# Two modulation blocks beside the first projection, multiplied by VectorE in pieces

### Which function is being tuned?

```python
def adaln(cond, w, b):
    m = jax.nn.silu(cond) @ w + b          # w: 2048 x 12288 per layer
    return [t[:, None, :] for t in jnp.split(m, 6, axis=-1)]
...
    shm_p, scm_p, gm_p, shf_p, scf_p, gf_p = adaln(ctx_cond, w_ada[layer], b_ada[layer])
    hp = rmsnorm(yp, g_pre_mix[layer]) * (1 + scm_p) + shm_p
    hs = rmsnorm(ys, g_pre_mix[layer]) * (1 + scm_s) + shm_s
    if layer % 2 == 0:
        op, ... = att_mixer_ctx(hp, w_att_in[li], w_att_out[li], sink_b[li])
        os_ = att_mixer_lat(hs, w_att_in[li], w_att_out[li], ...)
    ...
    yp = yp + gm_p * rmsnorm(op, g_post_mix[layer])
    hp = rmsnorm(yp, g_pre_ffn[layer]) * (1 + scf_p) + shf_p
    yp = yp + gf_p * rmsnorm(ffn(hp, w_ff1[layer], w_ff2[layer]), g_post_ffn[layer])
```

### Which lines change?

Blocks 12 and 13 of layer 0 become direct blocks (D), one ending in the second quarter of the first projection and one in the last; their pieces lie in columns 1024 to 2047 of `gate`. Those columns belong to the gate blocks 10 and 11, which are therefore made later, in the output projection, and `gate_of` waits for the gate block of its own column block. The number of A tiles beside the first projection goes from 40 (8 of them in the quarters 0 and 3 each, 12 in 1 and 2) to 32 (8, 12, 8, 4). A second picking matrix `pick_att` is written at the start, and the store of the last block of the projection stands ahead of `flush("att_in_3")`.

```diff
-ADA = [(0, b, "cols") for b in (0, 4, 1, 5, 2, 6)] + [(0, 8, "gate"), (0, 3, "cols"), (0, 7, "cols")]
-ADA += [(0, b, "gate") for b in range(9, 12)] + [(0, b, "cols") for b in range(12, 20)]
+ADA = [(0, b, "cols") for b in (0, 4, 1, 5, 2, 6)] + [(0, 8, "gate")]
+ADA += [(0, b, "cols") for b in (12, 3, 7)] + [(0, 9, "gate")] + [(0, b, "cols") for b in range(13, 19)]
+ADA += [(0, 10, "gate"), (0, 11, "gate"), (0, 19, "cols")]
...
-    ("att_in_1", "att_in", "MAAMAAMAMAAMAMAAMAMAM"),
-    ("att_in_2", "att_in", "MAAMAAMAMAAMAMAAMAMAM"),
-    ("att_in_3", "att_in", "MAMAMAAMAMAAMAMMM"),
+    ("att_in_1", "att_in", "MAAMAAMAMAAMAMAAMAMAMD"),
+    ("att_in_2", "att_in", "MMAMAMAAMAAMAAMMM"),
+    ("att_in_3", "att_in", "MAMAMAMAMMMDMM"),
...
+        pick_att = R[:, 14336:14336 + NG * 32].rearrange("p (g k) -> p g k", g=NG)
...
         def direct_home(b):
+            if DIRECT[b][0] in ("att_in_1", "att_in_3"):
+                return "gate"
...
+                lanes = pick_att if DIRECT[b][0] in ("att_in_1", "att_in_3") else pick
...
-                    mm = nc.tensor.matmul(ps[4][32 * g:32 * g + 32, :], pick[:, g, :], direct_sums[:, g, :],
+                    mm = nc.tensor.matmul(ps[4][32 * g:32 * g + 32, :], lanes[:, g, :], direct_sums[:, g, :],
...
-                    pe.wait_ge(ada_fin, ada_index(0, 9) + 1)
+                    pe.wait_ge(ada_fin, ada_index(0, 8) + 1)
...
-                    if m - 1 in ADA_AT:
+                    if m - 1 in ADA_AT and m != m0("att_out"):
                         ada_store(ADA_AT[m - 1])
...
-                col = 11 if T4.s.tiles == 4 else 20 + T4.blk
+                col = (8 if T4.s.tiles == 4 else 20) + T4.blk
...
+            picks(pick_att)
             ada_rows_out(0)
...
                 section(f"att_in_{q}")
+            ada_store(ADA_AT[m0("att_out") - 1])
             flush("att_in_3")
```

More of the change, by code:

```diff
@@ L529, in piece @@
                         sp.wait_ge(scanned, KC)
-                    elif direct_home(b) == "gate":
+                    elif DIRECT[b][0] == "ff2_0" and direct_home(b) == "gate":
                         sp.wait_ge(x_ready, 4)
-                    else:
+                    elif DIRECT[b][0] == "ff2_0":
                         sp.wait_ge(lo_ready, 2 * (m0("ff2_0") + 33) + 2)
@@ L1812, in _, with picks @@
             OP_SECTIONS = ("att_out", "ff2_0", "rec_out", "ff2_1")
+            def picks(to):
+                steps(V.memset(to[:, :, :], 0.0))
+                for g in range(NG):
+                    V.memset(to[:, g, g:NG + g + 1:NG], 1.0)
             V.memset(bias_rows[:, :], 0.0)
@@ L1867, in _ @@
             section("att_out")
-            steps(V.memset(pick[:, :, :], 0.0))
-            for g in range(NG):
-                V.memset(pick[:, g, g:NG + g + 1:NG], 1.0)
+            picks(pick)
             closing("att_out", 1, "ff1_0", 4 * KC)
```

### What does the profiler show before the change?

The page is one execution under the profiler, slowest core; times in us unless marked ns, Lnnn a source line. Parts: engine busy times, 40 slices in busy tenths (PEclk is TensorE's granted clock), DMA queues, the critical chain, the costliest instruction groups (busy, mean ns, idle before and its releaser), DMA issues.

```text
span 2407.2 us, 30523 instructions
## 1 busy us (share of the span) xinstructions
PE 2321.1 (96%) x12055; PEld 1825.2 (76%) x12055; DVE 1594.7 (66%) x2218; ACT 1054.3 (44%) x1404; POOL 82.3 (3%) x139
## 2 busy tenths in 40 slices
PE   6999999999999999999999999899999999999997
PEld 2766666678888887777777777777888888888886
DVE  3455754477777777778677668876787755555555
ACT  2422333343434344445444357844444444545443
POOL 2000000000000000000000011100000000000000
PEclk8999999999999999999999999999999999999999
DMA  8899887967686868777876967656777655555653
GB/s 299 307 335 333 311 307 266 330 242 278 219 293 225 284 212 296 263 253 277 305 260 208 323 214 259 206 175 223 261 222 226 202 185 184 197 190 183 207 194 104
DMA packets 306622, 593.21 MB, mean 246 GB/s; under 512 B 21520, under 2 KB 21776, under 8 KB 306224
## 3 DMA queue, kind: packets, MB, share of 16 engines
q1 hardware_dynamic: 300528, 576.91, 69.8%
q0 software_dynamic: 5952, 14.36, 2.0%
HBM read 587.76 MB, written 3.42 MB: 246 GB/s over the span
## 4 chain that ended last, share of the span: by engine, by line
PE 84%; DVE 5%; DMA 4%; ACT 3%; issue 2%; SPq 1%; POOL 0%; DVEq 0%; ACTq 0%; POOLq 0%
PE bank L744 22%; PE bank L734 14%; PE bank L735 14%; PE bank L736 14%; PE bank L746 11%; PE bank L680 4%; DVE w_lo L1369 2%; DMA raw<-in_w_ada 2%; PE bank L888 1%; PE bank L719 1%; DMA raw<-in_w_att_out 1%; ACT w_hi L1065 1%; PE bank L761 1%; DMA raw<-in_w_rec_in 1%; DMA raw<-in_w_att_in 1%
## 5 line engine op out<-in xcount | busy, mean ns | idle before, releaser
L1369 DVE TENSOR_TENSOR w_lo<-raw,w_hi 128x1024 fp32r<-128x1024 f32 x712 | 865.0, 1222 | 379.0 <-ACT w_hi L1065 374.5
L1065 ACT ACTIVATE w_hi<-raw 128x1024 fp32r<-128x1024 f32 x712 | 744.0, 1055 | 772.1 <-PE bank L746 332.7
L744 PE MATMUL bank<-xt,w_hi 128*128 128x512 f32 x2560 | 914.0, 401 | 9.7 <-DVE w_lo L1369 5.2
L746 PE MATMUL bank<-xt,w_lo 128*128 128x256 f32 x2560 | 718.0, 280 | 0.0
L734 PE MATMUL bank<-w_hi,xt 128*128 128x512 f32 x1568 | 622.8, 397 | 18.9 <-DVE w_lo L1369 16.2
L735 PE MATMUL bank<-w_lo,xt 128*128 128x512 f32 x1568 | 612.9, 391 | 0.0
L736 PE MATMUL bank<-w_hi,xt 128*128 128x512 f32 x1568 | 612.5, 391 | 0.0
L744 PEld LDWEIGHTS bank<-xt,w_hi 128*128 128x128 f32 x2560 | 481.4, 188 | 157.6 <-issue 23.4
L746 PEld LDWEIGHTS bank<-xt,w_lo 128*128 128x128 f32 x2560 | 484.1, 189 | 0.4
L734 PEld LDWEIGHTS bank<-w_hi,xt 128*128 128x128 f32 x1568 | 295.4, 188 | 136.7 <-issue 42.9
L736 PEld LDWEIGHTS bank<-w_hi,xt 128*128 128x128 f32 x1568 | 295.7, 189 | 63.1
(11 more groups left out here) (196 smaller groups left out, 986.5 us busy)
## 6 DMA issues: line engine op xcount, KB each, us to landing
raw<-in_w_ff SPq DMA_DIRECT2D x512, 512.0 KB, 4.8
raw<-in_w_ada SPq DMA_DIRECT2D x312, 512.0 KB, 6.4
raw<-in_w_att_in SPq DMA_DIRECT2D x72, 512.0 KB, 5.5
raw<-in_w_rec_in SPq DMA_DIRECT2D x64, 512.0 KB, 6.0
R<-in_w_ada SPq DMA_DIRECT2D x96, 256.0 KB, 5.8
raw<-in_w_att_out SPq DMA_DIRECT2D x32, 512.0 KB, 7.4
raw<-in_w_rec_out SPq DMA_DIRECT2D x32, 512.0 KB, 4.1
gate<-in_w_ada SPq DMA_DIRECT2D x48, 256.0 KB, 5.7
```

The costliest lines, as they stand in the source:

```text
L744: nc.tensor.matmul(ps[m][:, :], w_hi[:, h, k, m * P:(m + 1) * P], xt[:, c, :], start=(begin and k == 0), stop=False)
L746: mm = nc.tensor.matmul(ps[m][:, 0:NG * T], w_lo[:, h, k, m * P:(m + 1) * P], xt[:, c, 0:NG * T], start=False, stop=(end and k == 1))
L1065: nc.scalar.activation(w_hi[:, n % NSPLIT, :, :], raw[:, T4.p % NRAW, 2 * q:2 * q + 2, :], ACT.Copy)\
L1369: V.tensor_tensor(w_lo[:, n % NSPLIT, :, :], raw[:, T4.p % NRAW, 2 * q:2 * q + 2, :], w_hi[:, n % NSPLIT, :, :].bitcast(fp32), ALU.subtrac ...
```

### How fast was the old version?

| | |
|---|---|
| time, median of 3 (lowest to highest) | 2398.49 us (2397.0 to 2402.33) |
| time of the profiled execution, and its span | 2408.97 us, 2407.2 us |
| TensorE, VectorE, ScalarE busy share of the span | 96%, 66%, 44% |
| bytes moved, mean rate | 593.21 MB, 246 GB/s |
| chain that ended last: TensorE, VectorE, DMA, ScalarE | 84%, 5%, 4%, 3% |

### What was expected?

TensorE was taken to set the pace in the first projection, transfers close behind. Of 6.2 us of TensorE work removed, later landings would take about 2, leaving some 4 us saved: 2394.2 us, range 2389.5 to 2400.5.

### Faster or slower?

Change in run time: +0.18%.

The change makes the kernel slightly slower: 2404.87 us (2400.18 to 2409.7, 13 runs) against 2401.02 us (2396.77 to 2403.53, 13 runs), a ratio of 1.0018 with a 95% interval of 1.0011 to 1.0025. The two profiled executions stand the other way round, 2404.02 us after and 2408.97 us before. One execution is off by several microseconds, so times are compared by the sets of runs, and a trace is used only for where something happens.

What follows compares the result with a forecast made beforehand.

Steps and rivals of the forecast that it cites:

- TensorE's work falls by about 6 us: First projection: eight modulation tiles leave TensorE (7.4 us), two direct sums come in (1.2 us together), 6.2 us of work removed.
- VectorE has the room, being about half busy: First projection: VectorE gets 64 products of 0.75 us, 48 us, and has room for them.
- The second block's saving, in the last quarter, is kept: Last quarter of first projection: the second direct block's saving is kept, while later landings partly eat the first's.
- Transfers pulled forward cost about 2 us: First three quarters of first projection: 2.4 MB more, about 7 us at 333 GB/s; later landings take about 2 us of saving.
- only moved: The small gate and column products are only moved; the forecast gave them no cost.
- the strongest against the forecast: First projection: late piece holds VectorE's queue, low halves late, three or four 3 us stalls, 2403 us; slower by over 0.2%: 0.15.

### Why was the prediction wrong?

The forecast was 2394.2 us (2389.5 to 2400.5), 4 us faster than a median of 2398.49; measured was 2404.87 us, by the ratio to the kernel before 4.3 us slower. The step that failed is the one that took VectorE's 48 us of new products as free. The main cause is that VectorE had no room for them where they fell: with those products (the 64 multiply-and-add steps on pieces, 128 rows of modulation weights each, beside the first projection) shortened to 32 of 512 columns and everything else kept, but for one clearing at the start, the kernel took 2400.61 us instead of 2404.87, by the ratios to the kernel before 0.9995 instead of 1.0018, about 5.5 us.

- **TensorE's work falls by about 6 us (eight modulation tiles go, two direct sums of 0.6 us come): right, as far as it goes.** From 45 to 320 us, which cover the first projection, its modulation products fell from 44.0 to 36.1 us. The two direct sums took 2.1 us, 1.0 us each and not 0.6. That leaves 5.8 us. But TensorE's waits in that stretch are now these (who waited for whom, total, times, longest; `w_lo` is the low part of a weight tile, which VectorE must make before TensorE can finish the tile):

```profile
PE bank L739 <- DVE w_lo L1374: 13.3, 7, 5.7
PE bank L739 <- issue: 1.8, 2, 1.2
PE bank L728 <- issue: 0.9, 1, 0.9
```

  In the kernel before, and then with both blocks back on TensorE and only the two gate blocks made late, in the output projection, the same view has 10.4 and 8.7 us where this one has 16.0:

```profile
PE bank L734 <- DVE w_lo L1369: 9.9, 5, 5.8
PE bank L734 <- issue: 0.5, 2, 0.3
...
PE bank L739 <- DVE w_lo L1374: 8.5, 4, 5.8
PE bank L739 <- issue: 0.2, 1, 0.2
```

  The longest wait, 5.7 to 5.8 us, is that for the projection's first low part and stands in all three. The new waits, 5.6 to 7.3 us, are about what was saved. With the products shortened the waits come to 11.8 us. These are single executions: they show where the time goes, not its exact size.

- **"VectorE has the room, being about half busy": this step failed.** Half busy held for two of the three stretches of 60 us that it rests on (32.58 and 33.75 us busy). In the third, where the second block ends, VectorE was busy for 46.22 us before the change, and for 20.79 of its last 25 us.

  At the end of the projection two weight tiles in a row bring full rotary steps. For such a tile VectorE needs two low parts of 1.22 us, the sum of two banks at 1.28, rotary steps of about 2.4 us and, with the change, two products of 0.75: 7.6 us, against 6.1 without them. TensorE needs 5.5 us (24 matmuls 0.23 us apart). The modulation tiles that TensorE multiplies itself, about 1 us each, made a turn longer, and the change takes four of the eight out of this quarter; with all eight back, and only the gate blocks made late, TensorE was busy for all of these last 25 us. One of the turns holds a gate's store of 1.28 us as well.

  With the change a low part comes late, TensorE stands for 2.56 us, and behind that it runs with matmuls of 0.63 instead of 0.39 us: a mean clock of 0.93 over 25 us is another 1.75 us, an estimate from these two numbers. Together that is 4.3 us, more than the 3 us that the second block saves. That it equals the measured loss is chance, since other terms stand beside it. VectorE's busy time in the window does not tell the cases apart: 23.81 us with the change, 23.10 with short products, 22.95 with both blocks back on TensorE. The low part that stands behind other work does.

- **"The second block's saving, in the last quarter, is kept": failed.** That block alone made the kernel 4.6 us slower. At the end of the last quarter the transfers had room (0.73 of their time), and TensorE stood for 2.6 us all the same. In the quarter before, where nine of its pieces come, the transfers were full (1.00), so not all of the 4.6 us need come from the last quarter. With the products shortened in the last quarter alone the kernel took 2402.42 us, about 3.6 us less than the whole change by the middles (the intervals overlap), and the clock there stayed at 1.00.

- **Transfers pulled forward cost about 2 us: right in kind, the size not sure.** The transfers of 6.93 and 6.53 us in the chain before, which the forecast read as TensorE's waiting, are lengths of transfers: behind the first TensorE had waited 2.9 us, and from 275 to 300 us, around the second, 0.5 us. With the change the transfers from 120 to 180 us rose to 376 GB/s at a share of 1.03. With pieces of 32 columns the kernel took 2402.2 us, about 2.9 us less by the middles, with intervals that overlap. The Trainium skill, in "HBM Reference", section "Specifications (TRN2)", says that a core streaming alone gets well above its share of about 358 GB/s; the 376 GB/s here are above that share, by 5%.

- **The gates are "only moved": not settled.** With the late gates alone the kernel took 2402.49 us, 1.0008 (0.9998 to 1.0019): between nothing and 4.6 us. (Late gates are the two gate blocks that the change moves to the output projection.) In its trace TensorE waits 2.0 us in the output projection where the kernel before waits 0.3, and the clock over 405 to 425 us is 0.91 instead of 1.00, another 1.8 us by estimate.

By the middles, 5.8 us saved against 5.5 for the products, 2.9 for the bytes and 1.9 for the late gates leaves 4.5 us of loss, near the 4.3 measured. That the three add up was not tested, since no run took two of them away at once, and they may overlap: short products also give the piece buffers back sooner, and the queue that issues the weight transfers stood 18.3 us for these buffers instead of 27.2. Also open is why the first block alone (it ends in the second quarter) and the second alone cost as much (4.6 us each) as both together. In the traces of both runs the wait in the output projection (1.9 and 2.0 us) was followed by the lower clock, in that of the whole change (1.6 us) it was not; that this is the reason was not tested.

The way the time came out is the one named as the strongest against the forecast, low parts held up in VectorE's queue, but there a late piece was to hold the queue, with three or four more stalls of 3 us. The trace has five new ones of 0.9 to 2.6 us. VectorE stood 4.8 us for pieces in the whole change, and 8.1 us with short products, where the kernel was faster. So the pieces' landings were the smaller part, and the work itself held the queue for most of the loss.

### What carries over to other kernels?

Before work moves to an engine that looks half busy, add up that engine's work for one turn of the pacing loop at the place where the work lands, and compare it with the time of that turn: here 7.6 us against 5.5 us of matmuls, at the end of a projection in which VectorE had been busy for 57% of the time (156.6 of 275 us). A producer that is in the pacing engine's path, as VectorE's low parts are for TensorE, needs room in each turn and not on average. A short wait of a matmul stream can cost more than its length when the clock falls behind it: here 2.56 us of waiting and, by estimate, 1.75 us of lower clock.

### What did the runs show of the hardware that was not expected?

- Cutting a product from 512 to 32 columns cut its time only from 0.75 to 0.24 us. The Trainium skill, in "VectorE: DVE Perf Modes", section "The TRN2 errata — SBUF-src ops pay a fixed extra latency per instruction", says that each instruction from SBUF pays a fixed extra cost whatever its length. These two durations are in line with it: a straight line through them leaves 0.21 us at no columns, an estimate from the two alone.
- In all three traces that have the second block with full products, a gap of 2.56 or 2.57 us in a dense stream of matmuls was followed by the lower clock at the same place (0.93 over the window 275 to 300 us); with a gap of 1.1 us there the clock stayed at 1.00 in both traces with short products. The length of the gap alone does not decide it: in the output projection a gap of 1.98 us was followed by the lower clock (late gates alone, 0.91 over 405 to 425 us), and in the first projection one of 2.26 us was not (pieces of 32 columns, 1.00 over 110 to 140 us).
- Single executions of one kernel differ by more than the effect: the kernel before ranged from 2394.4 to 2406.16 us over 35 runs on one chip, and the profiled pair of this case pointed the wrong way by 5 us.
